# Block 1's rotary move of 64 partitions: a float32 product with a constant matrix, or two ScalarE copies

**Profile.** How to read it: one execution, slowest core, us unless ns; L and a number is a source line. 1 busy time by engine, 2 the same in 40 slices (tenths; PEclk the granted TensorE clock), 3 DMA queues, 4 the chain that set the end, 5 groups by cost and what they waited for, 6 DMA issues and landing times.

```text
span 2710.0 us, 41618 instructions
## 1 busy us (share of the span) xinstructions
PE 2652.8 (98%) x16146; PEld 2265.3 (84%) x16146; DVE 1350.3 (50%) x2433; ACT 1285.2 (47%) x2042; POOL 1623.3 (60%) x1252
## 2 busy tenths in 40 slices
PE   8999999999999999999999999999999999999999
PEld 7998888889887888786777888888888888999888
DVE  5875533277654335865532334431333855235644
ACT  6464544455544453445333433442443565445644
POOL 6778688778786884422233345344444635558787
PEclk9999999999999999999999999999999999999999
DMA  6458676444777653221122222223232423234455
GB/s 213 140 181 283 228 256 220 164 132 161 266 259 248 233 184 103 86 71 52 58 77 72 69 87 99 80 95 101 92 101 86 136 83 109 96 119 162 154 179 163
DMA packets 145011, 386.12 MB, mean 142 GB/s; under 512 B 11968, under 2 KB 64448, under 8 KB 144832
## 3 DMA queue, kind: packets, MB, share of 16 engines
q1 hardware_dynamic: 144832, 383.61, 42.2%
HBM read 382.51 MB, written 1.05 MB: 142 GB/s over the span
## 4 chain that ended last, share of the span: by engine, by line
POOL 50%; issue 45%; PE 4%; POOLq 1%; DMA 0%; DVE 0%; ACT 0%; DVEq 0%; ACTq 0%
POOL w_lo L952 50%; PE bank L1010 3%; PE bank L1014 1%; POOLq L949 0%; DMA raw<-stream 0%; POOLq L956 0%; PE bank L996 0%; PE bank L995 0%; PE bank L994 0%; ACT fc L1928 0%; DVE fc L2618 0%; DVE bank L2630 0%; POOLq L952 0%; DVE bank L2611 0%; DVE hid L2633 0%
## 5 line engine op out<-in xcount | busy, mean ns | idle before, releaser
L952 POOL TENSOR_TENSOR w_lo<-raw,w_hi 128x512 fp32r<-128x512 f32 x1248 | 1623.1, 1330 | 1076.8 <-ACT w_hi L1507 1074.3
L1507 ACT ACTIVATE w_hi<-raw 128x1024 fp32r<-128x1024 f32 x624 | 656.3, 1055 | 381.7 <-DMA raw<-stream 136.9
L994 PE MATMUL bank<-hl,w_hi 128*128 128x256 f32 (+1 forms) x2000 | 682.3, 341 | 3.5 <-DVE hl L1971 1.6
L996 PE MATMUL bank<-hl,w_lo 128*128 128x256 f32 (+1 forms) x2000 | 667.8, 334 | 0.0
L995 PE MATMUL bank<-hl,w_hi 128*128 128x256 f32 (+1 forms) x2000 | 667.7, 334 | 0.0
L994 PEld LDWEIGHTS bank<-hl,w_hi 128*128 128x128 f32 x2000 | 379.5, 190 | 48.4 <-issue 7.4
L995 PEld LDWEIGHTS bank<-hl,w_hi 128*128 128x128 f32 x2000 | 379.7, 190 | 40.7 <-issue 3.6
L996 PEld LDWEIGHTS bank<-hl,w_lo 128*128 128x128 f32 x2000 | 379.5, 190 | 37.9
L1010 PE MATMUL bank<-hl,w_hi 128*128 128x512 f32 x1296 | 339.8, 395 | 2.8 <-POOL w_lo L952 2.5
L1010 PEld LDWEIGHTS bank<-hl,w_hi 128*128 128x128 f32 x1296 | 231.8, 189 | 50.9 <-issue 10.1
L1014 PEld LDWEIGHTS bank<-hl,w_lo 128*128 128x128 f32 x1296 | 178.9, 190 | 13.1
(11 more groups left out here) (327 smaller groups left out, 4161.3 us busy)
## 6 DMA issues: line engine op xcount, KB each, us to landing
raw<-stream SPq DMA_DIRECT2D x624, 512.0 KB, 3.3
spare_lo<-stream SPq DMA_DIRECT2D x32, 512.0 KB, 5.8
mix<-stream SPq DMA_DIRECT2D x32, 512.0 KB, 6.0
spare_hi<-stream SPq DMA_DIRECT2D x32, 512.0 KB, 5.6
xs<-x_rows SPq DMA_DIRECT2D x4, 256.0 KB, 3.9
xs<-ctx_rows SPq DMA_DIRECT2D x1, 1024.0 KB, 13.1
out_rows<-xs SPq DMA_DIRECT2D x8, 128.0 KB, 2.8
dec<-decay SPq DMA_DIRECT2D x1, 768.0 KB, 9.9
```

The lines of the kernel that those rows point to most:

```text
L952: last = nc.gpsimd.tensor_tensor(w_lo[:, unit % SPLIT, part], raw[:, unit % RAW, part], w_hi[:, unit % SPLIT, part], ALU.subtract)
L994: nc.tensor.matmul(acc, wh, x[:, 0, k, c0:c1], start=k == 0, stop=False)
L996: last = nc.tensor.matmul(acc, wl, x[:, 0, k, c0:c1], start=False, stop=k == t.k - 1)
L1507: nc.scalar.activation(w_hi[:, n % SPLIT, :], raw[:, n % RAW, :], ACT.Copy).then_inc(hi_ready, 1)
```

**Timings so far.**

| what | value |
|---|---|
| time, median of 3 runs | 2709.92 us (2708.34 to 2710.64) |
| span of the profiled execution | 2710.0 us |
| TensorE (PE) busy | 2652.8 us, 98% |
| VectorE (DVE) busy | 1350.3 us, 50% |
| ScalarE (ACT) busy | 1285.2 us, 47% |
| GpSimd (POOL) busy | 1623.3 us, 60% |
| VectorE busy in 50 to 60, 60 to 70, 70 to 80 us | 9.12, 8.85 and 9.41 us of 10 |
| ScalarE busy in the same three | 9.91, 3.96 and 4.20 us of 10 |

**Task.**

```python
def rotary(x, positions):
    half = x.shape[-1] // 2
    inv_freq = ROPE_BASE ** (-jnp.arange(half, dtype=jnp.float32) / half)
    ang = positions.astype(jnp.float32)[..., None] * inv_freq
    cos = jnp.cos(ang)[:, :, None, :]
    sin = jnp.sin(ang)[:, :, None, :]
    x1, x2 = x[..., :half], x[..., half:]
    return jnp.concatenate([x1 * cos - x2 * sin, x2 * cos + x1 * sin], axis=-1)
...
    rq = rotary(rq.reshape(bsz, t, RET_HEADS, RET_HEAD_DIM), positions)
    rk = rotary(rk.reshape(bsz, t, RET_HEADS, RET_HEAD_DIM), positions)
    rv = rv.reshape(bsz, t, RET_HEADS, RET_HEAD_DIM)
    y_b = head_norm(retention(rq, rk, rv), ret_gn_w, center=True) * jax.nn.silu(rg)
...
    y_c = head_norm(gated_linear_attention(gq, gk, gv, log_a), gla_gn_w, center=False) * jax.nn.silu(gr)
```

**Modification.** The product with the constant matrix `rot_ret` (`X[0] = rot_ret^T rq_raw`, 128x128 by 128x512, float32) goes from TensorE's list, and the matrix from the constants. In its place ScalarE has a step `rot` at the same place of `MIX1`: it copies partitions 64 to 127 of `rq_raw` with factor -1 into partitions 0 to 63 of the same bank, waits for that copy, and then copies partitions 0 to 63 into partitions 64 to 127. VectorE's part is unchanged. ScalarE now waits for `rot_used` (VectorE has read the bank of the head before), where TensorE did.

```diff
@@ -22,6 +22,7 @@
 
 CONV = 512
 RH, RD = 4, 128
+HALF = RD // 2
 GH, GK, GV = 4, 64, 128
 GTAU = 16.0
 RANK = 16
@@ -382,7 +383,7 @@
 
 
 
-CONST_PARTS = [("ones", P), ("ident", P), ("rot_ret", P), ("rot_att", P), ("upto", P), ("from", P),
+CONST_PARTS = [("ones", P), ("ident", P), ("rot_att", P), ("upto", P), ("from", P),
                ("one64", P), ("cos_ax", SEQ), ("sin_ax", SEQ), ("inv_freq", 1)]
 CONST = {}
 for _name, _n in CONST_PARTS:
@@ -408,7 +409,6 @@
                 r[base + i, base + half + i] = 1.0
         return r
 
-    at("rot_ret")[:] = rotation(RD // 2)
     at("rot_att")[:] = rotation(AD // 2)
     at("upto")[:] = p <= n
     at("from")[:] = p >= n
@@ -1227,14 +1227,6 @@
                                                     v_("gla_w_a2", l, j * P, P)[0:RANK, :], ga_t[:, :],
                                                     start=True, stop=True)
                         last.then_inc(logit_done, 1)
-                    elif step == "rot":
-                        pe.wait_ge(tile_out, outs["r", i])
-                        if i == 0:
-                            pe.wait_ge(logit_out, l + 1)
-                        else:
-                            pe.wait_ge(rot_used, RH * l + i)
-                        nc.tensor.matmul(X[0][:, :], c_("rot_ret"), rq_raw[:, i, :, :], start=True, stop=True)\
-                            .then_inc(rot_done, 1)
                     elif step == "score":
                         q, k = rqk[:, i, 0, :], rqk[:, i, 1, :]
                         E.need(qk_ready)
@@ -1655,6 +1647,7 @@
                     elif step == "r":
                         take(rq_raw[:, i, 0, :], c0, c1, scale=RD ** -0.5)
                         take(rq_raw[:, i, 1, :], c0, c1)
+                        at["r", i] = E.seen[tile_done.name]
                     elif step == "rv":
                         take_values(rv, i)
                     elif step == "gv":
@@ -1698,6 +1691,14 @@
                             at_c = VEC["c"][0]
                             nc.scalar.activation(silu_c[:, :, :], vec[:, at_c:at_c + 2 * KD], ACT.Silu)\
                                 .then_inc(silu_c_ready, 1)
+                    elif step == "rot":
+                        act.wait_ge(tile_out, at["r", i])
+                        if i:
+                            act.wait_ge(rot_used, RH * l + i)
+                        turned = X[0][:, :].rearrange("p (a n) -> p a n", a=2)
+                        C.do(nc.scalar.activation(turned[0:HALF], rq_raw[HALF:P, i, :, :], ACT.Copy, scale=-1.0))
+                        C.settle()
+                        nc.scalar.activation(turned[HALF:P], rq_raw[0:HALF, i, :, :], ACT.Copy).then_inc(rot_done, 1)
                     elif step == "diff":
                         split_freed()
                         E.need(lev_diff)
```

**Outcome.** Change in run time: +0.54%.

The changed kernel takes 2724.88 us, median of 5 runs (2722.03 to 2726.61), where the kernel before, run beside it, takes 2709.84 us (2704.35 to 2710.64). The ratio is 1.0054, 95% interval 1.0043 to 1.0064: slower by 15.0 us.

The account below looks back on a forecast made before the run. TensorE, busy almost without a break, was taken as the bound: 6 to 8 us late less 2 us slack costs 4 to 6 us per layer, 8 to 12 in both; 2709.9 + 10 = 2720 us, between 2705 and 2729.

Parts of the forecast that it names:

- a chain of ScalarE, VectorE and TensorE: Block 1's retention heads: ScalarE's copies delay VectorE's sine product, then TensorE's gated-attention products reading k_dec; slower had chance 0.68.
- The loss of 10 us: Whole kernel: the sum of 8 to 12 us lost over both layers, added to 2709.9 us.
- Two copies take about 1.3 us per head: ScalarE, each retention head: two copies of 512 elements, the second after the first, estimated at 1.3 us.
- VectorE is late by 1.4 us at the third head, and by 6 to 8 us per layer: VectorE's sine product moves by 1.4 us at one head; delays of four heads add up to 6 to 8 us.
- Some 2 us of slack ahead of TensorE's level products: VectorE ended k_dec some 2 us before TensorE read it; used up after two heads, then TensorE waits.
- 4 to 6 us per layer are left as a loss: TensorE, per layer: late arrival of 6 to 8 us less 2 us slack, with no later idle time to recover.
- TensorE has 7.6 us less to do: TensorE: eight rotations of 0.95 us go, about 7.6 us, the gain if nothing else ended later.
- the best case: Copies fit ScalarE's 4.35 us idle before each difference, TensorE keeps 7.6 us: 2702 us; faster had chance 0.13.

**Why the prediction was right.**

The main cause of the 15.0 us is the place of the copies. ScalarE's two copies per head stand in its list behind the `gdec` activations of the same level, which need VectorE's difference, and behind the tile copies next to them; VectorE cannot make its sine product until they are done. In the changed kernel VectorE waited 22.1 us for them in eight heads (1.3 us per layer for TensorE's product before), and TensorE 11.3 us for `k_dec`, where it had not waited before. Moving the same copies ahead of the wait for that difference brought the time from 2724.9 to 2709.2 us, against 2710.7 us for the kernel before beside it.

**Slower, at 2720 us in 2705 to 2729, by a chain of ScalarE, VectorE and TensorE.** Right in direction and in mechanism; the measured time is 2724.88 us. The loss of 10 us was too small by a third. One step came out right by luck, and one term was missing, as told below.

**Two copies take about 1.3 us per head.** They took 0.59 and 0.60 us, and 1.22 us from start to end. Half the partitions did not halve the time: 128x512 takes 0.63 us. The Trainium skill, *ScalarE: Activation LUTs*, section "What ACT_TABLE_LOAD costs", gives for a tile of 128 partitions with immediate scale and bias 186 ns and 0.833 ns for each element of the free axis, which makes an estimate of 0.61 us for 512 and 0.20 us for 16. The trace agrees, on 64 partitions: 0.59 to 0.60 us for 64x512 and 0.18 us for 64x16.

**VectorE is late by 1.4 us at the third head, and by 6 to 8 us per layer.** The sum held, but by luck. Counted from the start of the logit products, VectorE ended `k_dec` of the four heads 4.3, 5.3, 5.8 and 7.4 us later than before in the first layer, and 4.2, 6.5, 6.8 and 7.1 us later in the second. So the heads do not add 1.4 us each (four of those are 5.6 us, less than the 6 to 8 us forecast): more than half of the delay comes with the first head, and little with the third. At the first head ScalarE also loads a table of 1.28 us between its two `gdec` activations, and in the first layer it is still at earlier work when the difference comes; VectorE waited there 3.95 us in the first layer and 2.19 us in the second. At the third head the copies came as forecast: the sine product began 3.1 us behind the start of ScalarE's first `gdec` activation, where it had been 1.75 us. But VectorE's difference and cosine product ahead of it took 0.69 us each instead of 1.60 and 1.76 us, with GpSimd idle at that moment, waiting for ScalarE's high halves of the weights. Most of the delay was won back so, and VectorE's wait of 2.55 us is longer than its delay. *SBUF — State Buffer* of the Trainium skill says, in section "Who interferes with whom", that a VectorE instruction with two inputs in SBUF contends with a GpSimd instruction that reads SBUF, which fits: the cosine product has both in SBUF, and took 1.77 us at 67.22, with GpSimd at work until 68.43, against 0.69 us at 77.06, with GpSimd idle; the sine product, with one input in a bank, took 0.69 us in all eight heads. No run here changed GpSimd's work alone.

**Some 2 us of slack ahead of TensorE's level products, used up after two heads, then TensorE waits.** In the first layer before, `k_dec` was done 2.0 to 4.3 us ahead of the four level products. The waits came from the first head on, since that head alone was late by 4.3 us: 0.91, 3.34 and 1.17 us at the first three level products of the first layer.

**4 to 6 us per layer are left as a loss.** At the fourth level product TensorE was 5.5 and 5.6 us later than before, so up to there the forecast held. The missing term lies behind it: the forecast let TensorE feel the delay only where it reads `k_dec`, but ScalarE's tile copies stand behind the delayed `gdec` activations too. Between the fourth and the fifth level product TensorE waited 1.1 us for the copy `o_ret` and 0.8 us for `w_lo` in each layer, where it had waited 0.4 us in the first and not at all in the second, and the stretch from the logit products to the last level product ended 6.9 and 7.6 us longer. In all TensorE waited 7.9 us for ScalarE's tile copies in the two stretches, against 0.8 us before. Up to the last level product it made up hardly any of this. The mean granted clock was 1.00 in these stretches before and after, so the clock has no part in it.

**How the cost parts into place and length.** With copies of 64x16 at the same place, which take 0.18 us each, the kernel still took 2719.4 us, 9.4 us above the kernel before; with the full copies it is 15.0 us. Full copies beside the kept product, which nobody waits for, cost 2.4 us. So the load on ScalarE is a small part and the order in its list the large one.

**TensorE has 7.6 us less to do, and would keep them in the best case, 2702 us.** The saving is much smaller. With neither product nor copies the kernel took 2708.3 us against 2710.7 us, which is within the noise, and the stretches shrank by 2.1 us, not 7.6. TensorE was busy 5.8 us less there, 0.7 us for each product and not 0.95, and waited 3.6 us more. The first head's product was hidden, in the first layer, behind a late copy of `rq_raw` (the wait for it grew from 0.8 to 1.6 us), and the waits for GpSimd's low halves of the weights grew from 0.4 to 0.9 us in the first layer and from 1.0 to 2.6 us in the second. So 2702 us was out of reach for this order of steps, whatever ScalarE did. The best case had also read ScalarE's 4.35 us of idle time at the third head as standing before each difference; before the four differences of the first layer it was none, 1.1, 4.4 and 4.8 us. With the copies moved ahead of the difference the kernel is level with the kernel before, 0.9992 (0.9982 to 1.0002).

**What to carry to other kernels.**

Before work goes from a full engine to one that is half idle, look where in the list of the idle engine it lands and what stands ahead of it there. Idle time that an engine spends waiting for another one is free only for work that stands ahead of that wait in its list; work behind the wait comes later still, and the other engine may be the one that needs it. Here the same two copies per head cost 15 us behind the wait and nothing measurable ahead of it. And a busy engine's saved time is worth only what the engines that feed it let it use: here 7.6 us of products, left out with nothing in their place, gave 2.4 us. A run with the work simply left out gives that number first.

**What was not expected of the hardware.**

In a run in which ScalarE gave only a semaphore signal where the two copies had stood, the signal did not wait for the activations ahead of it in the list: it went out at 61.6 us, while the tile copy ahead of it ran from 62.32 to 62.69 us. That fits the Trainium skill, *Advanced Engine Details and Errata*, section "Sequencer and Instruction Queues", by which the sequencer pushes engine instructions into a queue and starts control instructions itself. To mark finished work, the signal has to hang on the activation itself, as it does in the changed kernel.
